# The first projection stage in six output tiles abreast, with its shift and scale loaded tile by tile

## The edit

- Six output tiles (the first three `w_in` chunks) stand abreast, in eight steps of one inner tile. The second and third chunk get high and low buffers of their own; all three come in two parts (inner tiles 0 and 1, then 2 to 7).
- The columns of `w_ada` for the first norm are reordered on the host, so that one chunk holds shift and scale of one inner tile. Step k sums the rows of chunk k+1 and turns them, apart from each other, between the groups of matmuls.
- The eight chunks use the buffers 5, 7, 0, 1, 2, 5, 7, 5. As before, a load into a used buffer waits until the rows of its last chunk are summed, and SyncE issues its loads in order: chunks 3 to 7 of `w_ada`, then the fourth chunk of `w_in`, then chunks 8 and 9 of `w_ada`.
- VectorE takes four items of the later `w_ada` work (chunks 8 and up) behind each of the inner tiles 3 to 7, in the same loop that makes these tiles' inputs.
- `c`, `c_2`, the identity and the vector tables (transposed on the host) come in one load of 128 rows; the four turns of `vecs` are gone. The inverse deviation is copied from PSUM to SBUF by ScalarE.
- The fourth chunk's high part waits for `w_used` at 2, counted at the last step of the odd tiles, and goes to buffer 1.
- The turns of `ckvT` and the first logits come one tile later.

```diff
-ADA_AFTER = {5: 1, 6: 2, 8: 1, 9: 1, 10: 1, 11: 1, 12: 1}
-
-ADA_PAIRS = ((0, 4), (1, 5), (2, 6), (3, 7))
-ADA_PE = [c for pair in ADA_PAIRS for c in pair]
-ADA_BUF = [0, 2, 5, 7, 1, 4, 6, 8] + [n % 4 for n in range(ADA_ATT - ADA_FIRST)] + [0, 2, 3, 9]
+ADA_AFTER = {6: 2, 7: 1, 8: 1, 9: 1, 10: 1, 11: 1, 12: 1}
+ADA_STEPS = {3: 4, 4: 4, 5: 4, 6: 4, 7: 4}
+
+ADA_PE = list(range(ADA_FIRST))
+ADA_BUF = [5, 7, 0, 1, 2, 5, 7, 5] + [n % 4 for n in range(ADA_ATT - ADA_FIRST)] + [0, 2, 3, 9]
...
-X_BANK = (0, 1, 2, 3, 4, 7, 0, 1)
+X_BANK = (0, 1, 2, 3, 4, 7, 5, 0)
+FIRST_CHUNKS = 3
+FIRST_PARTS = (slice(0, 2), slice(2, KD))
+N_SMALL = 2 * KD + P + 512
...
+                sp.wait_ge(s_lo, max(n - 1, FIRST_CHUNKS) if half is None else n - 1)
                 kn, cn = src.shape[1], src.shape[2]
                 sp.dma_start(w_stage[b][:, 0:kn, 0:cn], src).then_inc(s_stage[b], 16)
...
-                    sp.wait_ge(s_xt, KD)
+                    sp.wait_ge(s_wused, FIRST_CHUNKS)
...
 
-            ada_dma(ADA_PE[0])
-            ada_dma(ADA_PE[1])
-
-            def first_chunk_dma(h):
-                ks = slice(h * KD // 2, (h + 1) * KD // 2)
-                sp.dma_start(w_stage[0][:, ks, :], w_chunk(a["w_in"], W_IN_COLS[0] // NCOL, h * KD // 2, KD // 2)).then_inc((s_stage0, s_stage[0])[h], 16)
-
-            first_chunk_dma(0)
-            w_in_dma(1)
-            ada_dma(ADA_PE[2])
-            ada_dma(ADA_PE[3])
-            first_chunk_dma(1)
-            for c in ADA_PE[4:]:
+            def first_dma(c, q):
+                ks = FIRST_PARTS[q]
+                sp.dma_start(first_stage[c][:, ks, :], w_chunk(a["w_in"], W_IN_COLS[c] // NCOL, ks.start, ks.stop - ks.start)).then_inc(
+                    s_first1[min(c, 1)] if q else s_first0, 16)
+
+            ada_dma(0)
+            for c in range(FIRST_CHUNKS):
+                first_dma(c, 0)
+            ada_dma(1)
+            first_dma(0, 1)
+            ada_dma(2)
+            first_dma(1, 1)
+            first_dma(2, 1)
+            for c in range(3, ADA_FIRST):
                 ada_dma(c)
-            w_in_dma(2)
             w_in_dma(3)
             ada_dma(ADA_FIRST)
             ada_dma(ADA_FIRST + 1)
@@ -517,12 +513,12 @@
             sp.dma_start(causal[:], a["causal"]).then_inc(s_const, 16)
             sp.dma_start(kvg[:], a["kv_norm_g"].to_broadcast([P, P])).then_inc(s_const, 16)
             ada_dma(ADA_FIRST + 2)
+            w_in_dma(4)
             ada_dma(ADA_FIRST + 3)
-            for n in range(N_IN - 4):
-                if ADA_FIRST + 4 + n < ADA_ATT:
-                    ada_dma(ADA_FIRST + 4 + n)
+            for n in range(1, N_IN - 4):
+                if ADA_FIRST + 3 + n < ADA_ATT:
+                    ada_dma(ADA_FIRST + 3 + n)
...
-            high_ks = slice(KD // 2, KD)
-            pool.wait_ge(s_hi, 2)
-            pool.wait_ge(s_lo1, 1)
-            nc.gpsimd.tensor_tensor(w_lo[0][:, high_ks, :], w_stage[0][:, high_ks, :], w_hi[0][:, high_ks, :].bitcast(F32),
-                                    ALU.subtract).then_inc(s_lo, 2)
+            def first_lo_part(c, q, done):
+                ks = FIRST_PARTS[q]
+                pool.wait_ge(s_fhi, done)
+                nc.gpsimd.tensor_tensor(first_lo[c][:, ks, :], first_stage[c][:, ks, :], first_hi[c][:, ks, :].bitcast(F32),
+                                        ALU.subtract).then_inc(s_flop, 1)
+
+            first_lo_part(2, 0, 3)
+            first_lo_part(1, 1, 5)
             for n in range(3, C_OUT + 2):
                 if n == 3:
                     pool.wait_ge(s_lo, 3)
...
-                    mm = pe.matmul(bank[5 + o % 2][r:r + 1, 0:NCOL], c_act[:, 0, t:t + 1], ada_stage[c][:, t, :],
+                    mm = pe.matmul(bank[6][r:r + 1, o % 2 * NCOL:(o % 2 + 1) * NCOL], c_act[:, 0, t:t + 1], ada_stage[o][:, t, :],
...
-            def ada_turns(j):
-                ada_turn(2 * j)
-                ada_turn(2 * j + 1)
-
-            def ada_pair(j):
-                ada_rows(2 * j)
-                ada_rows(2 * j + 1)
-                ada_turns(j)
...
-            pe.wait_ge(s_vec, 16)
-            for q, rows in enumerate(VROWS):
-                mm = pe.transpose(bank[6][:, q * P:q * P + rows], vrow[0:rows, q, :], ident[0:rows, 0:rows])
-            mm.then_inc(s_vt, 1)
-            for k in (6, 7):
-                pe.wait_ge(s_xTr if k % 2 == 0 else s_xTo, 1)
-                for t in range(TT):
-                    mm = x_turn(k, t)
-                mm.then_inc(s_xt, 1)
+            pe.wait_ge(s_xTr, 1)
+            for t in range(TT):
+                mm = x_turn(KD - 1, t)
+            mm.then_inc(s_xt, 1)
             pe.wait_ge(s_cact, 1)
             ada_rows(0)
             pe.wait_ge(s_xTr, 3)
             pe.wait_ge(s_diag, TT)
             pe.matmul(bank[4][:], ones[:], rstd[:], start=True, stop=True).then_inc(s_spread, 1)
             pe.wait_ge(s_xTo, 3)
-            pe.wait_ge(s_vcol, 3)
-            ada_rows(1)
-            keep_warm(4, 3)
-            ada_turns(0)
+            ada_turn(0)
             keep_warm(14, 3)
...
+            FIRST_LO = (((s_flov, 1), (s_flov, 3)), ((s_flov, 2), (s_flop, 2)), ((s_flop, 1), (s_flov, 4)))
+
+            def first_tiles(k, c):
+
+                q = 0 if k < FIRST_PARTS[0].stop else 1
+                if k == FIRST_PARTS[q].start:
+                    pe.wait_ge(*FIRST_LO[c][q])
+                for t in (2 * c, 2 * c + 1):
+                    m = 1 - t % 2 if c == 1 else t % 2
+                    wh, wl = first_hi[c][:, k, m * P:(m + 1) * P], first_lo[c][:, k, m * P:(m + 1) * P]
+                    pe.matmul(first_dst[t], wh, act_hi[:, k, :], start=(k == 0), stop=False)
+                    if t == 0:
+                        pe.wait_ge(s_alo, k + 1)
+                    pe.matmul(first_dst[t], wh, act_lo[:, k, :], start=False, stop=False)
+                    mm = pe.matmul(first_dst[t], wl, act_hi[:, k, :], start=False, stop=(k == KD - 1))
+                    if k == KD - 1:
+                        mm.then_inc((s_acc, s_wused)[t % 2], 1)
+
+            first_dst = [acc_bank()[:] for _ in range(2 * FIRST_CHUNKS)]
+            for k in range(KD):
+                if k < KD - 1:
+                    if k:
+                        ada_rows(k + 1)
+                pe.wait_ge(s_ahi, k + 1)
+                first_tiles(k, 0)
+                if k < KD - 1:
+                    if not k:
+                        ada_rows(k + 1)
+                    else:
+                        ada_turn(k + 1)
+                first_tiles(k, 1)
+                if not k:
+                    ada_turn(k + 1)
+                first_tiles(k, 2)
+
+            for n in range(FIRST_CHUNKS, N_IN):
+                chunk_ready(n)
                 b = n % 2
-                if n == 0:
-                    dst = [acc_bank()[:] for _ in range(4)]
-                    first = [(dst[0], 0, slice(0, P), s_acc), (dst[1], 0, slice(P, 2 * P), s_wused)]
-                    second = [(dst[2], 1, slice(P, 2 * P), s_acc), (dst[3], 1, slice(0, P), s_wused)]
-                    pe.wait_ge(s_lo0, 1)
-                    abreast(first, 0, (0, 1))
-                    ada_pair(1)
-                    pe.wait_ge(s_lo1, 1)
-                    abreast(second, 0, (0, 1))
-                    abreast(first, 0, (2, 3))
-                    ada_pair(2)
-                    abreast(second, 0, (2, 3))
-                    ada_pair(3)
-                    chunk_ready(1)
-                    abreast(first + second, 0, (4, 5))
-                    abreast(first, 0, (6, 7))
-                    abreast(second, 0, (6, 7))
-                elif n == 1:
-                    pass
-                elif n >= 9:
+                if n >= 9:
...
             def hi_part(n, b, half):
 
-                act.wait_ge(s_stage[b], half * 16 + 16)
+                act.wait_ge(s_stage[b], half * 16 + (16 * b - 16))
                 if not isinstance(n, int) or n >= 2:
                     act.wait_ge(s_wused, n - 1)
                 nc.scalar.activation(w_hi[b][:], w_stage[b][:], ACT.Copy).then_inc(s_hi, 1)
 
-            nc.scalar.dma_start(ident[:], a["ident"]).then_inc(s_ident, 16)
-            nc.scalar.dma_start(c_sb[:, 0, :], a["c"].rearrange("o (p t) -> (o p) t", t=KD)).then_inc(s_c, 16)
-            nc.scalar.dma_start(c_sb[:, 1, :], a["c_2"].rearrange("o (p t) -> (o p) t", t=KD)).then_inc(s_c, 16)
-            nc.scalar.dma_start(vrow[:], a["vecs"].rearrange("(q r) c -> r q c", r=P)).then_inc(s_vec, 16)
-            act.wait_ge(s_c, 32)
-            nc.scalar.activation(c_act[:], c_sb[:], ACT.Silu).then_inc(s_cact, 1)
+            nc.scalar.dma_start(small[:], a["small"]).then_inc(s_small, 16)
+            act.wait_ge(s_small, 16)
+            nc.scalar.activation(c_act[:].rearrange("p b k -> p (b k)"), c_sb[:], ACT.Silu).then_inc(s_cact, 1)
...
-            act.wait_ge(s_vt, 1)
-            nc.scalar.activation(vcol[:, 0:208], bank[6][:, 0:208], ACT.Copy).then_inc(s_vcol, 1)
```

(192 more changed lines are left out.)

36 lines of the change are left out of this document (2 added, 34 removed).

## The program it belongs to

```python
c_act = jax.nn.silu(c)
mod = c_act @ w_ada[l] + b_ada[l]
sh1, sc1, ga1, sh2, sc2, ga2 = [m[:, None, :] for m in jnp.split(mod, 6, axis=-1)]
h = rmsnorm(x, g_attn[l]) * (1.0 + sc1) + sh1
proj = h @ w_in[l]
qa, ka, va, qb, ckv, qi, ki, wi = jnp.split(proj, offsets, axis=-1)
...
# attention, w_out, gated feed-forward, then the whole second block
```

## Where the time went without the edit

| what | value |
|---|---|
| time, median of 3 | 1052.66 us (1052.36 to 1052.85) |
| the profiled execution, its own time | 1052.62 us |
| span of its trace | 1050.8 us |
| TensorE busy | 1031.8 us, 98% of the span |
| chain that ended last | TensorE 95% of the span |
| VectorE, ScalarE, GpSimd busy | 671.2, 431.6, 471.5 us |
| first projection matmul starts | 28.52 us |
| fourth weight chunk's matmuls start | 71.9 us |
| granted TensorE clock, 10 to 20 us and 20 to 25 us (afterwards 1.00) | 0.72 and 0.88 |
| DMA rate in 45 to 50 us | 423 GB/s |
| VectorE's scaling of two inner tiles (L1936), ScalarE's high part of two (L1457) | 1.41 us, 1.34 us |

### One profiled run, no edit

The page is one execution under the profiler, slowest core; times in us unless marked ns, Lnnn a source line. Parts: engine busy times, 40 slices in busy tenths (PEclk is TensorE's granted clock), DMA queues, the critical chain, the costliest instruction groups (busy, mean ns, idle before and its releaser), DMA issues.

```text
span 1050.8 us, 13984 instructions
## 1 busy us (share of the span) xinstructions
PE 1031.8 (98%) x5166; PEld 832.8 (79%) x5166; DVE 671.2 (64%) x1268; ACT 431.6 (41%) x601; POOL 471.5 (45%) x176
## 2 busy tenths in 40 slices
PE   6999999999999999999999999999999999999997
PEld 4687787677888888888888888888887777888886
DVE  4557998786776322432348223499999999986322
ACT  3344324885343221212222322443536888362232
POOL 0033353682425353443443535346774766633340
PEclk8999999999999999999999999999999999999999
DMA  9774222140324334344354232224222222323212
GB/s 375 284 299 144 81 81 80 42 162 2 120 81 176 144 120 150 129 149 170 121 194 186 80 110 91 89 92 134 106 85 76 80 80 90 112 80 107 93 41 80
DMA packets 23570, 129.13 MB, mean 123 GB/s; under 512 B 3552, under 2 KB 6496, under 8 KB 9184
## 3 DMA queue, kind: packets, MB, share of 16 engines
q1 hardware_dynamic: 22272, 127.61, 33.5%
q10 hardware_dynamic: 1248, 0.86, 0.3%
HBM read 126.36 MB, written 2.10 MB: 122 GB/s over the span
## 4 chain that ended last, share of the span: by engine, by line
PE 95%; DMA 1%; ACT 1%; POOL 1%; DVE 1%; issue 0%; ACTq 0%; DVEq 0%
PE bank L731 23%; PE bank L733 23%; PE bank L732 23%; PE bank L1076 2%; PE bank L1047 2%; PE bank L919 2%; PE bank L743 1%; PE bank L1303 1%; PE bank L1305 1%; PE bank L1304 1%; PE bank L745 1%; PE bank L744 1%; DMA vrow<-in_vecs 1%; PE bank L1261 1%; POOL w_lo L605 1%; PE bank L937 1%
## 5 line engine op out<-in xcount | busy, mean ns | idle before, releaser
L605 POOL TENSOR_TENSOR w_lo<-w_stage,w_hi 128x2048 fp32r<-128x2048 f32 x77 | 368.1, 4780 | 478.4 <-ACT w_hi L1374 478.4
L731 PE MATMUL bank<-act_hi,w_hi 128*128 128x512 f32 x832 | 329.3, 396 | 0.1
L733 PE MATMUL bank<-act_hi,w_lo 128*128 128x512 f32 x832 | 323.9, 389 | 0.0
L732 PE MATMUL bank<-act_lo,w_hi 128*128 128x512 f32 x832 | 323.9, 389 | 0.0
L1374 ACT ACTIVATE w_hi<-w_stage 128x2048 fp32r<-128x2048 f32 x78 | 149.3, 1914 | 232.9 <-PE bank L733 212.1
L731 PEld LDWEIGHTS bank<-act_hi,w_hi 128*128 128x128 f32 x832 | 156.2, 188 | 37.9 <-issue 4.9
L732 PEld LDWEIGHTS bank<-act_lo,w_hi 128*128 128x128 f32 x832 | 156.3, 188 | 32.8 <-issue 1.4
L733 PEld LDWEIGHTS bank<-act_hi,w_lo 128*128 128x128 f32 x832 | 156.2, 188 | 32.8
L2306 DVE SCALAR_TENSOR_TENSOR bank<-v_pad,vcol,bank 128x512 f32<-128x512 f32 x208 | 138.2, 746 | 0.0
L731 PE MATMUL bank<-ff_hi,w_hi 128*128 128x512 f32 x176 | 69.8, 396 | 0.0
L733 PE MATMUL bank<-ff_hi,w_lo 128*128 128x512 f32 x176 | 69.0, 392 | 0.0
(11 more groups left out here) (352 smaller groups left out, 1664.7 us busy)
## 6 DMA issues: line engine op xcount, KB each, us to landing
w_stage<-in_w_in SPq DMA_DIRECT2D x30, 1024.0 KB, 4.8
w_stage<-in_w_gu SPq DMA_DIRECT2D x22, 1024.0 KB, 4.8
ada_stage<-in_w_ada SPq DMA_DIRECT2D x20, 1024.0 KB, 10.7
w_stage<-in_w_out SPq DMA_DIRECT2D x12, 1024.0 KB, 5.0
ada_stage<-in_mod_w SPq DMA_DIRECT2D x12, 1024.0 KB, 4.8
w_stage<-in_w_down SPq DMA_DIRECT2D x8, 1024.0 KB, 4.9
late_stage<-in_w_ada SPq DMA_DIRECT2D x4, 1024.0 KB, 8.3
w_stage<-in_pw_w SPq DMA_DIRECT2D x4, 1024.0 KB, 4.8
```

The source lines that it names most:

```text
L605: nc.gpsimd.tensor_tensor(w_lo[b][:], w_stage[b][:], w_hi[b][:].bitcast(F32), ALU.subtract).then_inc(s_lo, 1)
L731: pe.matmul(dst, wh, rhs_hi(k), start=(first and k == 0), stop=False)
L732: pe.matmul(dst, wh, rhs_lo(k), start=False, stop=False)
L733: mm = pe.matmul(dst, wl, rhs_hi(k), start=False, stop=(last and k == n_k - 1))
```

## Expected

TensorE, busy for 98% of the span, was taken to bound the kernel. The terms -8.4 + 3 + 1 + 13.3 + 5.3 + 3 made +17.2 us, so 1070 us, range 1060 to 1078.

## Timing with the edit

The kernel now needs 1.9% more time.

The changed kernel takes 1072.79 us (median of 4, 1070.92 to 1074.3) beside 1052.76 us before (median of 4): a ratio of 1.0189, 95% interval 1.0172 to 1.0207. It is slower by 1.9%. The span of the profiled execution grew from 1050.8 to 1070.3 us, by 19.5 us.

The account below looks back on a forecast made before the run.

Parts of the forecast that it names:

- earlier first projection matmul: Start of the kernel: TensorE's first projection matmul comes at about 20 us instead of 28.5, -8.4 us.
- row sums and turns in seven single sets, not three pairs: First stage: seven single row sums and turns split around matmuls, with more hand-overs than three pairs, about +3 us.
- row copy held up by ScalarE's first high parts: First stage: ScalarE's first high parts hold up one row copy, about +1 us.
- stand at inner tile 4: Step 4: TensorE waits while VectorE needs chunk 8 of w_ada, issued behind chunk 7, before making tile 4's input, +13.3 us.
- stand before the fourth chunk: Fourth chunk: its high part starts only when tile 4 of 6 is done, its low part follows, +5.3 us.
- lower clock behind the two stands: After the new stands: TensorE's granted clock falls, as after the earlier 5.4 us idle time, estimated +3 us.
- a microsecond in this stage is a microsecond at the end: First stage: TensorE never waits from 28.5 us on, so each microsecond of earlier start or standing still reaches the end.
- The strongest way to the other side: Loads chained behind chunk 5's rows arrive before VectorE asks, leaving only the smaller stand: about 1050.5 us; no separate chance given.

## Afterwards

### Why the prediction was right

The forecast was 1070 us, in a range of 1060 to 1078; the kernel took 1072.8. The main cause: TensorE stands still in two places, 13.2 us at inner tile 4 and 5.3 us before the fourth weight chunk, each from the order in which the changed kernel issues work and not from added work. With the loads of two later `w_ada` chunks and of the fourth weight chunk put ahead of the one load whose buffer comes free last, the changed kernel fell from 1072.8 to 1056.5 us. With the fourth chunk's high part made earlier as well it took 1052.3 us, the time of the kernel before.

Point by point, for the growth of the span by 19.5 us:

| term | forecast | measured |
|---|---|---|
| earlier first projection matmul (28.52 to 18.60 us) | -8.4 | -9.9 |
| row sums and turns in seven single sets, not three pairs | +3 | +2.7 |
| row copy held up by ScalarE's first high parts | +1 | +1.5 |
| input of inner tile 2 late | 0 | +1.7 |
| stand at inner tile 4 | +13.3 | +13.2 |
| stand before the fourth chunk | +5.3 | +5.3 |
| lower clock behind the two stands | +3 | +4.7 (2.7 in the stage, 2.0 behind it) |

The hand-overs: the undisturbed step on one inner tile took 5.80 us, its 18 matmuls 4.1 at 0.228 us each, so 1.7 for a set and 11.9 for seven, where a pair had taken about 3.05 and three 9.2. The clock: 0.50 and 0.96 in the two stretches of 60 to 70 us lose 2.5 and 0.2 us, and 0.92 over 88.8 to 113.8 us loses 2.0. These terms make 19.2 of the 19.5 us; the rest is within the turns of `ckvT` and of the indexer weights, which now come behind the fourth chunk's first tile, and the rounding of the windows.

- That a microsecond in this stage is a microsecond at the end was right: one and the same GpSimd operation starts at 807.63 us before and at 827.05 us after, 19.4 of the 19.5 us later, and beyond 113.8 us the granted clock is 1.00 in both kernels until TensorE's last matmuls.
- The long stand was right in cause and size. The forecast was that VectorE waits for a load issued behind another whose buffer comes free only at the start of step 4, while step 4 needs what VectorE makes next: 9.8 us of loads, 1.65 of items, 1.9 for the tile's input. Measured from the end of the row sums at 46.98 us, the load was there after 9.8 us, the four items took 1.3 and the input 2.0. With the items taken out of the loop the kernel took 1057.2 us, with the items kept and the loads reordered 1056.5: it was the order of the loads, not the items' work.
- The stand before the fourth chunk was right in size (5.32 us), but it does not tell what its cure brings. With the high part made earlier alone the kernel took 1068.9 us, 3.9 less and not the 7 that were expected, since GpSimd's 4.8 us operation then ran beside VectorE's small ones and held one of them for 2.82 us. TensorE stood 1.80 us before the last step, and the low clock behind that cost 1.7 us.
- A term that was put at nothing is the input of inner tile 2. VectorE made a low part beside GpSimd, in 3.75 instead of 1.76 us, and the tile's input came behind it. In the changed kernel's trace this delay hides under a clock of 0.66 in 30 to 35 us (1.7 us). Three of the five variants that were run had a clock of 1.00 there and stands of 0.85 to 0.90 us at this tile instead, and reached inner tile 3 at the same time, 40.00 to 40.05 us against 40.14. No run took the collision itself away, so the 1.7 us are read from the rows and not tested.
- The term that was mis-sized is the clock's: +3 was estimated from one low stretch at the start of the kernel before (0.72 and 0.88), and 4.7 was lost, as each of the two stands was followed by its own low stretch. The other way, the sum had no term of its own for the low clock that went away at the start, where 10 to 25 us now have 1.00; the start, forecast at 20 us, came 1.4 us earlier. So the sum came out near in part by luck: a start 1.5 us better stands against 1.7 us each for the clock and for inner tile 2.
- The strongest way to the other side was that the loads are there before VectorE asks for them, which was put at 1050.5 us. The kernel with the loads reordered is just that case, and it took 1056.5 us. The estimate had counted the stand before the fourth chunk, but had subtracted 3 us for the clock at the start, of which the earlier start shows 1.5, and it had nothing for the late input of inner tile 2 or for the low clock behind the stand that was left (0.66 in 70 to 80 us, about 2.2 us of matmul time).

The earlier start itself bought nothing that can be measured once both stands were gone (ratio 0.9996, 0.9987 to 1.0006). On that kernel's trace the 9.9 us went into the dearer hand-overs (2.7), stands of 1.5 and 1.8 us that were left, the late inner tile 2 (1.7), and a clock of 0.66 in 65 to 70 us (1.7). With GpSimd's operation cut into quarters as well the kernel took 1050.6 us, 0.2% below the time before (interval of the ratio 0.997 to 0.999).

### What to carry to other kernels

When an engine takes filler work into a loop that feeds the critical path, follow the load of the filler back through the queue that issues it: one load that waits for a buffer holds every load behind it, and the critical engine with them. Price a stand together with the low clock that follows it, and before a cure moves work earlier, see which engine's small, urgent operations it will then run beside. Here a start 9.9 us earlier was worth nothing until the stages behind it could take their work earlier too.

### What the runs showed of the hardware

- A VectorE operation with both inputs in SBUF waited in these rows until GpSimd, at work on SBUF operands, had ended. With both stands removed, a one-column operation of 0.16 us took 2.83 us and ended with GpSimd's, and one of 1.76 us took 3.74 us when it started 1.3 us into GpSimd's of 3.46 us. The operation just ahead of the first of these, with one input in PSUM, took its usual 0.16 us while GpSimd ran. The Trainium skill states this in its page SBUF — State Buffer, section Who interferes with whom: a VectorE instruction with two SBUF inputs contends with a GpSimd one that reads SBUF. In its section Summary: rules for kernel authors it adds that of the two "the second one to issue fully blocks until the first finishes". The traces agree, and the run with quarters shows that GpSimd lets VectorE in between its operations: the one-column operation took 0.75 us.
- The later `w_ada` items show the same from the side of their operands. In the kernel before, the running sum of the first of them lay in PSUM (`bank`), and five items took 2.05 us in the middle of GpSimd's operation. The change moved it to SBUF (`tmp`), and in the kernel without items in the loop five of them, started 1.05 us ahead of GpSimd's operation, took 6.31 us. The first two rows are of the kernel before, the last two of the kernel without items in the loop:

```profile
65.44 2.05 DVE L1843 SCALAR_TENSOR_TENSOR bank<-ada_stage,c_act,bank 128x256 f32<-128x256 f32 x5
...
63.41 4.62 POOL L605 TENSOR_TENSOR w_lo<-w_stage,w_hi 128x2048 fp32r<-128x2048 f32 x1 [22.84 <-ACT w_hi L1374]
...
67.62 6.31 DVE L1834 SCALAR_TENSOR_TENSOR tmp<-ada_stage,c_act,tmp 128x256 f32<-128x256 f32 x5
...
68.67 4.58 POOL L601 TENSOR_TENSOR w_lo<-w_stage,w_hi 128x2048 fp32r<-128x2048 f32 x1 [37.16 <-ACT w_hi L1365]
```

- The granted clock fell behind a stand as short as 1.5 us in the changed kernel (0.66 in 30 to 35 us), and stayed at 1.00 there in three of the six kernels with this stage, behind stands of 1.26 to 1.51 us. Matmuls came 0.43 us apart behind the long stand (a clock of 0.50, which is 1.2 GHz) instead of 0.23 at 1.00, close to half the rate. The Trainium skill, in TensorE: Matmul & The Clock Gate, section What's actually happening, tells of two levels, half and full, and calls the half rate the default that activity lifts; the spacing of the matmuls agrees with the two levels.
- The low clock cost its full price only where TensorE had work ready. The 1.7 us lost to it in 30 to 35 us moved the start of the next step by 0.1 us, since with the clock at 1.00 TensorE waited for VectorE there.
